# Laying out tokens, caches and states in device memory as the stages read them, with no transposes of inputs on the chip

## The chip, the cores and the metric

One core of one Trainium2 chip runs the whole program: two layers of one inference step, in one launch. The metric is device microseconds of that launch. Work that the host does to lay out arrays before the launch, or to turn outputs after it, is not in the time.

## The reference

256 prompt tokens and 8 sequences of 4 sample tokens (288 rows of 1024) pass through two layers. Cut to what matters here:

```python
def mixer(h, prm, past):
    (q, kc, vc, ks, vs, kw, vw, g_nsa, u, o_pre, if_pre, g_a, g_b) = split_cols(h @ prm['w_in'])
    ...
    pc = past['cmp'][pt].reshape((b, past_len) + past['cmp'].shape[2:])
    psl = past['slc'][pt].reshape((b, past_len) + past['slc'].shape[2:])
    ...
    o_win = window_attn(q, win_all[:, :, 0], win_all[:, :, 1], q_pos, k_pos, table)
    o_cmp, o_sel = nsa_core(q, kc_all, vc_all, ks_all, vs_all, q_pos, table, prm['cmp_pe'], prm['cmp_w1'], prm['cmp_w2'])
    ...
    o_m, (c_new, n_new, m_new), conv_new = mlstm_branch(u, o_pre, if_pre, conv_prev, m_state, ...)
    merged = jax.nn.sigmoid(g_a) * (o_nsa @ prm['w_up_a']) + jax.nn.sigmoid(g_b) * (o_m @ prm['w_up_b'])
    return merged @ prm['w_out'], (new_cmp, new_slc, new_win, c_new, n_new, m_new, conv_new)

def compress(kv, pe, w1, w2):
    blocks = jnp.concatenate([ch[:, :-1], ch[:, 1:]], axis=2) + pe[:, None, :]
    hid = jax.nn.gelu(jnp.einsum('bnlhd,lde->bnhe', blocks, w1))
    return jnp.einsum('bnhe,ed->bnhd', hid, w2)
```

A layer is norm, one wide input projection, two mixers side by side (sparse attention with a compressed, a selected and a window branch; an mLSTM with a short convolution), the merge, an output projection, norm, and a feed-forward: dense in layer 0, the best 2 of 8 experts in layer 1. The sample sequences bring a past: pages of keys and values for the compressed and the selected branch (found through a page table), a window buffer, and the mLSTM's states C, n, m and conv. The new states are outputs.

## The kernel before

Everything is float32 in one large buffer (the arena); each engine's program is written out by hand and waits on semaphores, so the order on an engine is the order of the code. Activations lie with their dimension across the 128 partitions and the 288 tokens along the free axis; a projection is a sum of matmuls over 8 chunks of 128. TensorE's matmuls come from the helper `mm` (line 822), its transposes from `tr` (line 826). ScalarE's copies show as line 1521, its functions as 1518, most of VectorE's two-operand work as 1924. SyncE's queue loads weights, GpSimd's queue loads pages and states and stores results; GpSimd looks up a page's number ahead of each page's load.

The inputs lie in device memory by rows of tokens, so the chip turns them. The places, in order of the program, with the lines of the profile:

- **Start.** After 12 warming matmuls and the two that make the bias rows, TensorE turns the 152 weight vectors (2 transposes) and the tokens (24 transposes into four PSUM banks, lines 851 to 860). ScalarE copies them out to `xT` (1559 to 1562), VectorE weights each chunk (1990), and the query projection starts, 32 matmuls with the 8 of the sum of squares after the first 8. For those 8 ScalarE needs constants of the load `setup_in`, a table load and 8 squares. The constants, the first weights and the tokens come in on SyncE's queue.
- **Convolution state.** 4 transposes after the query projection (899 to 902), copied into `uext` by ScalarE.
- **Compressed pages.** GpSimd loads 8 sequences' pages into `cmpN` (64 loads over two layers, 2716) once the tokens are turned, and later the prompt's own new rows from the output just stored. After the input projections TensorE turns 9 groups of 4 (963 to 973) through two PSUM banks; ScalarE copies out the even groups, VectorE the odd ones (2078), into `kvT2`; a bank is turned into again only when it is copied. In between VectorE shifts the gate rows (2068, 2069: `if_ev`). Then come the 6 transposes of the prompt's keys (`kt_pe`), and the 32 matmuls of `compress`'s first product (986 to 991, 285 columns each).
- **Past keys of the selected and the window branch.** 32 transposes a layer in two halves of 16 (`keys_turned`, 1096), the first half in two parts between the last heads of the prompt's attention, the second after the first sample scores; ScalarE and VectorE copy them to `kTs`. GpSimd loads keys and values of the first four sequences when the compressed groups are turned, the keys of the last four when `hid_pe` is done, their values when the first sample values are done, and the state C between (2776).
- **State n.** One transpose with those of the gate rows (1196).
- **New states.** 6 transposes of n and of the convolution's tail between the last two halves of the merge (1304 to 1311), three copies, four stores.

The query of the first compressed product, as it stands before (line 989):

```python
m = mm(ps[:, 6 + v, 0:285], cw1[:, v, j, :], kvT2[:, v, j % 8, :, j // 8:j // 8 + NC_BLK], j == 0, j == 15)
```

Here the 15 innermost elements lie side by side.

Of the kernel before, what the change touches and what calls it, by code (L numbers as in the profile page):

```python
# [20 lines left out]
P = 128  # L21
# [170 lines left out]
def build(nc, a, outs):  # L192
    with ExitStack() as ctx:
# [55 lines left out]
        cmpN = take(9 * 512, X_at).rearrange("p (s c) -> p s c", s=9)  # L249
# [7 lines left out]
        kvT2 = take(2 * 8 * 19 * 16, Y_at).rearrange("p (v r s y) -> p v r s y", v=2, r=8, s=19)  # L257
        swK = [take(2048, at).rearrange("p (r b g c) -> p r b g c", r=2, b=4, g=2) for at in (X_at, Y_at)]
        C0 = take(NB * MH * 129, Y_at).rearrange("p (b h e) -> p b h e", b=NB, h=MH)
        cvp_at = Y_at + 4096  # L260
        cvp = take(512, cvp_at)
        Z_at = pos[0]
        take(KD * N)
        kTs = take(2048, Z_at).rearrange("p (r b x) -> p r b x", r=2, b=4)
# [21 lines left out]
        nout = take(256, B_at + 2380)  # L286
        stmp = take(132, B_at + 2636)
        nsum = take(129, B_at + 2380)
        cvo = take(512, B_at)
# [11 lines left out]
        nld = take(P)  # L301
# [22 lines left out]
        vrow = take(2 * P, ring0 + 2 * SLOT + 2720)  # L324
# [3 lines left out]
        xtok = take(3 * D, Z_at).rearrange("p (m c) -> p m c", m=3)  # L328
# [35 lines left out]
        mhigh = [alias(f"dense_high_{i}", 2048, Y_at + 2048 * i) for i in range(2)]  # L364
# [114 lines left out]
        def ev(name, per=1):  # L479
# [5 lines left out]
        s_xin, cb_in = ev("x_in"), ev("bias_constants_in", 16)  # L485
# [3 lines left out]
        w8_pe, vt_pe0, xt_pe, bias_pe, bs_pe = ev("setup_tensor", 15).steps(1, 1, 8, 4, 1)  # L489
        warm_ev, w8_ev, bs_ev = ev("setup_vector", 3).steps(1, 1, 1)  # L490
        vt_ev0, xt_ev, bias_ev = ev("setup_scalar", 13).steps(1, 8, 4)
        sq_ev, ss_pe0, var_ev, sd_ev, h_ev = ev("sq_done", KD), ev("sumsq_pe"), ev("var_done"), ev("std_done"), ev("h_done", KD)
        cvp_in, cmp_in = ev("conv_in", 16), ev("cmp_in", 16 * 34)
        q_pe, cv_pe, kv_pe, u_pe, o_pe, if_pe, ct_pe, kt_pe, hid_pe, mqk_pe, kc_pe = ev("mixer_tensor", 43).steps(
            4, 1, 8, 4, 4, 1, 9, 1, 2, 8, 1)
        xg_ev, q_ev, kv_ev, u_ev, cst_ev, uc_d, if_ev, qz_ev = ev("mixer_vector", 26).steps(8, 4, 6, 4, 1, 1, 1, 1)
        cv_ev, gs_ev, o_ev, uc_a, ct_a, kt_ev, lf_a, lf_a2, row_a, hid_ev, kc_a = ev("mixer_scalar", 19).steps(
            1, 1, 4, 1, 5, 1, 1, 1, 1, 2, 1)
        lf_d, ct_d, lf_d2, row_d, c_ev, mqk_ev, hidr_ev, kc_d = ev("compress_vector", 19).steps(1, 4, 1, 1, 2, 8, 1, 1)
# [6 lines left out]
        sw_in = ev("past_in", 28 * 16)  # L506
        skt_pe, skt_a, skt_d = ev("skt_pe", 8), ev("skt_evA", 4), ev("skt_evD", 4)
# [4 lines left out]
        m0_in, c0_in, n0_in = ev("m0_in", 16), ev("c0_in", 16), ev("n0_in", 16)  # L512
# [23 lines left out]
        cp_pe, om_pe, no_pe = ev("mlstm_out_tensor", 6).steps(1, 4, 1)  # L536
# [7 lines left out]
        st_kv, st_state = ev("st_kv", 16 * 12), ev("st_state", 16 * 8)  # L544
# [86 lines left out]
        def compressed(s, v):  # L631

            x = ps[:, 4 + s % 2, 256 * v:256 * v + 256]
            return kvT2[:, v, :, s:18:9, :], x.rearrange("p (h y r) -> p r h y", h=KVH, r=8)

# [4 lines left out]
        def _(sp):  # L640
            sp.dma_start(xtok[:, 0:2, :], a["x_prompt"].rearrange("b (m p) c -> p (b m) c", p=P)).then_inc(s_xin.sem, 16)
            sp.dma_start(xtok[0:NS, 2, :], a["x_sample"].rearrange("b t c -> (b t) c")).then_inc(s_xin.sem, 16)
# [60 lines left out]
            sp.wait_ge(vt_pe0.sem, vt_pe0.at(0))  # L703
# [116 lines left out]
        def _(pe):  # L820
# [30 lines left out]
            pe.wait_ge(s_xin.sem, s_xin.at(0, 80))  # L851
            tr(ps[:, 2, 0:P], vrow[:, 0:P])
            tr(ps[:, 2, P:P + 24], vrow[0:24, P:2 * P]).then_inc(vt_pe0.sem, 1)
            for k in range(KD):
                if k >= 4:
                    pe.wait_ge(xt_ev.sem, xt_ev.at(0, k - 3))
                b = 4 + k % 4
                for m in range(3):
                    i = tr(ps[:, b, m * P:m * P + ROWS[m]], xtok[0:ROWS[m], m, k * P:k * P + P])
                i.then_inc(xt_pe.sem, 1)  # L860
# [21 lines left out]
            for l in range(2):  # L882
# [16 lines left out]
                pe.wait_ge(cvp_in.sem, cvp_in.at(l))  # L899
                for h in range(MH):  # L900
                    m = tr(ps[:, 7, h * 24:h * 24 + 24], cvp[0:24, h * P:h * P + P])
                m.then_inc(cv_pe.sem, 1)

                for f in range(2):
                    for part in range(2):
# [3 lines left out]
                        for m in range(3):  # L909
                            b = (4 + 3 * f + m) % 8  # L910
                            r = slice(m * P, m * P + ROWS[m])
                            if part == 0 and b < 2:
                                pe.wait_ge(q_ev.sem, q_ev.at(l, b + 1))
                            elif part == 0 and b == 7:
                                pe.wait_ge(cv_ev.sem, cv_ev.at(l))
# [47 lines left out]
                pe.wait_ge(cmp_in.sem, cmp_in.at(l))  # L963
                for s in range(9):
                    if s >= 2:
                        taken = ct_a if s % 2 == 0 else ct_d
                        pe.wait_ge(taken.sem, taken.at(l, s // 2))
                    x = cmpN[:, s, :].rearrange("p (u x) -> p u x", u=4)
                    for v in range(2):
                        for h in range(KVH):  # L970
                            o = (v * KVH + h) * P
                            m = tr(ps[:, 4 + s % 2, o:o + P], x[:, v * KVH + h, :])
                    m.then_inc(ct_pe.sem, 1)
# [1919 lines left out]
```

## Time and profile before

| | |
|---|---|
| median of 3 runs | 1577.52 us (1575.74 to 1582.42) |
| profiled execution | span 1578.1 us; no other time is listed for it |
| TensorE busy | 1552.6 us, 98% of the span |
| VectorE, ScalarE, GpSimd busy | 685.9, 407.1, 168.7 us |
| transposes (line 826) | 393 |
| HBM read, written | 402.25 MB, 22.19 MB |

TensorE is busy nearly always, so a time is read from the chain of waits (which work ended each wait) and from the timeline of single stages. A row "x16" of the chain is 16 instructions run one behind another. A float32 matmul is two instructions, a transpose one.

### The profile page before, as it was taken

To read this page: it belongs to the slowest core of one execution; us is meant where nothing else is said; L and a number is where in the kernel's file an instruction comes from. 1 tells how busy PE (TensorE), PEld (TensorE's weight loads), DVE (VectorE), ACT (ScalarE), POOL (GpSimd) and SP (SyncE) were. 2 spreads that over 40 slices of the span, in tenths; PEclk is the share of its full clock that TensorE was granted. 3 is DMA by queue.
4 is the path that set the end of the run, shared out by engine and by line. 5 is a ranking of instruction groups with operands and counts; after the bars stand their busy time and mean duration, and the time that the engine had idled before them with its cause. 6 is when DMAs were issued, how large, how long until landed. Compare 5 with 4: busy or idle time off the path is not lost.

```text
span 1578.1 us, 33276 instructions
## 1 busy us (share of the span) xinstructions
PE 1552.6 (98%) x13884; PEld 1218.2 (77%) x13884; DVE 685.9 (43%) x1617; ACT 407.1 (26%) x852; POOL 168.7 (11%) x239
## 2 busy tenths in 40 slices
PE   9999999999999999999999999999999999999998
PEld 6877776799999978777768477777777777777774
DVE  3563524776654266353364442324242331324235
ACT  3342433253433234343323101011111111010102
POOL 4231012200000043301320100000000000000000
PEclk9999999999999999999999999999999999999999
DMA  9749253555545296524349699999999999999993
GB/s 282 201 149 279 81 134 81 175 176 165 161 154 174 88 235 187 157 81 123 93 135 388 249 364 424 411 420 408 423 407 421 410 416 422 410 425 398 424 422 153
DMA packets 149774, 422.38 MB, mean 268 GB/s; under 512 B 15974, under 2 KB 109446, under 8 KB 124996
## 3 DMA queue, kind: packets, MB, share of 16 engines
q1 hardware_dynamic: 136768, 381.62, 64.9%
q0 software_dynamic: 12448, 38.45, 8.0%
q8 instruction: 109, 1.79, 0.5%
q10 hardware_dynamic: 420, 0.28, 0.1%
q14 instruction: 29, 0.24, 0.0%
HBM read 402.25 MB, written 22.19 MB: 269 GB/s over the span
## 4 chain that ended last, share of the span: by engine, by line
PE 95%; DVE 3%; DVEq 1%; issue 1%; ACT 0%
PE ps L822 92%; PE ps L826 3%; DVE arena L1924 2%; DVEq L2162 1%; DVE arena L2163 0%; DVE arena L2671 0%; DVE arena L2078 0%; ACT arena L1521 0%; ACT arena L1518 0%; DVEq L2172 0%; DVE arena L2069 0%; DVE arena L2068 0%; DVEq L2081 0%; DVE arena L2345 0%; DVE arena L2083 0%
## 5 line engine op out<-in xcount | busy, mean ns | idle before, releaser
L822 PE MATMUL ps<-arena 128*128 128x288 f32 (+17 forms) x2560 | 456.9, 357 | 7.5 <-DVE arena L1924 2.3
L822 PEld LDWEIGHTS ps<-arena 128*128 128x128 f32 (+8 forms) x2560 | 319.6, 166 | 128.3 <-issue 53.5
L822 PE MATMUL ps<-weights_in,item_rows 128*32 128x384 f32 (+1 forms) x4608 | 348.3, 450 | 0.0
L822 PEld LDWEIGHTS ps<-weights_in,item_rows 128*32 128x32 f32 x4608 | 282.0, 110 | 60.0 <-issue 8.2
L1924 DVE TENSOR_TENSOR arena<-arena,ps 96x384 f32<-96x384 f32 (+7 forms) x138 | 66.9, 518 | 466.8 <-ACT arena L1518 439.3
L1518 ACT ACTIVATE arena<-ps 32x384 f32<-32x384 f32 (+5 forms) x174 | 78.4, 451 | 646.9 <-PE ps L822 635.0
L822 PE MATMUL ps<-weights_in,gated 128*32 128x512 f32 x2040 | 240.5, 592 | 0.0
L822 PEld LDWEIGHTS ps<-weights_in,gated 128*32 128x32 f32 x2040 | 128.6, 110 | 79.9 <-issue 76.5
L2589 DVE STREAM_TRANSPOSE gated<-arena 32x192 f32<-32x192 f32 (+1 forms) x384 | 135.2, 352 | 7.7
L822 PE MATMUL ps<-weights_in,item_first 128*32 128x384 f32 x1536 | 132.6, 490 | 1.0 <-issue 0.8
L822 PEld LDWEIGHTS ps<-weights_in,item_first 128*32 128x32 f32 x1536 | 93.1, 111 | 37.2 <-issue 14.3
L1518 ACT ACTIVATE arena<-arena 128x128 f32<-128x128 f32 (+12 forms) x191 | 75.4, 409 | 125.9 <-DVE arena L1924 79.3
L1521 ACT ACTIVATE arena<-ps 128x512 f32<-128x512 f32 (+18 forms) x186 | 75.3, 446 | 123.9 <-PE ps L822 95.5
L822 PE MATMUL ps<-rows_high,ffn_high 128*128 128x288 f32 x352 | 104.6, 297 | 0.0
L822 PE MATMUL ps<-rows_low,ffn_high 128*128 128x288 f32 x352 | 103.8, 295 | 0.0
L822 PE MATMUL ps<-rows_high,ffn_low 128*128 128x288 f32 x352 | 103.5, 294 | 0.0
L1924 DVE TENSOR_TENSOR ffn_low<-ffn_in,ffn_high 128x2048 fp32r<-128x2048 f32 (+1 forms) x34 | 74.8, 2226 | 37.1 <-ACT ffn_high L1521 37.0
L1924 DVE TENSOR_TENSOR arena<-ps,arena 128x256 f32<-128x256 f32 (+8 forms) x104 | 42.5, 425 | 78.1 <-PE ps L822 74.4
L1521 ACT ACTIVATE ffn_high<-ffn_in 128x2048 fp32r<-128x2048 f32 (+1 forms) x34 | 62.0, 1854 | 30.8 <-PE ps L822 30.8
L826 PE MATMUL ps<-arena 128*128 128x128 f32 (+6 forms) x393 | 60.8, 282 | 6.8 <-DVE arena L1924 3.0
L822 PEld LDWEIGHTS ps<-rows_high,ffn_low 128*128 128x128 f32 x352 | 66.3, 188 | 0.0
L822 PEld LDWEIGHTS ps<-rows_low,ffn_high 128*128 128x128 f32 x352 | 66.1, 188 | 0.1
(216 smaller groups left out, 1583.0 us busy)
## 6 DMA issues: line engine op xcount, KB each, us to landing
weights_in<-in_moe_w SPq DMA_DIRECT2D x142, 1536.0 KB, 13.2
weights_in<-in_moe_w SPq DMA_DIRECT2D x48, 1024.0 KB, 12.8
ffn_in<-in_ffn_w SPq DMA_DIRECT2D x30, 1024.0 KB, 7.7
arena<-in_w_in SPq DMA_DIRECT2D x32, 384.0 KB, 4.0
arena<-in_w_out SPq DMA_DIRECT2D x16, 384.0 KB, 3.7
token_slots<-arena SPq DMA_DIRECT2D x13, 384.0 KB, 7.2
dense_in<-in_w_in SPq DMA_DIRECT2D x8, 594.0 KB, 6.9
arena<-in_cache_cmp POOLq DMA_DIRECT2D x64, 64.0 KB, 6.7
```

The costliest lines, as they stand in the source:

```text
L822: return nc.tensor.matmul(out, lhsT, rhs, start=start, stop=stop)
L826: return nc.tensor.transpose(out, x, ident[0:k, 0:k])
L1518: return nc.scalar.activation(out, x, f, **kw)
L1521: return nc.scalar.activation(out, x, ACT.Copy, scale=scale)
L1924: return V.tensor_tensor(out, x, y, op)
L2162: dve.drain()
L2589: i = V.transpose(gT[c % 2][part, 0:CHW[c] // P, rows], gm[rows, 0:CHW[c]].rearrange("p (f x) -> p f x", x=P)[:, :, part])
```

## The change

The host writes each input as its reader wants it, and turns two outputs back. On the chip:

- tokens come as one array by dimension, in two loads straight into `xT`; the weight vectors come turned;
- the convolution state comes by dimension; ScalarE copies it from SBUF;
- each compressed page comes by dimension, one load a page straight into the place from which `compress` reads; `kvT2` is now ordered (group, block row, position), so the 15 elements that the product reads side by side before now lie 8 floats apart; the prompt's own rows are still turned, 4 transposes instead of 36, and ScalarE alone copies them;
- keys of the selected pages and of the window come turned, straight into two buffers `kTs`; the loads of keys, of values and of C move on GpSimd's queue to other waits;
- state n comes by dimension, and the new n and convolution tail are stored by dimension, two stores instead of four.

```diff
-            sp.dma_start(xtok[:, 0:2, :], a["x_prompt"].rearrange("b (m p) c -> p (b m) c", p=P)).then_inc(s_xin.sem, 16)
-            sp.dma_start(xtok[0:NS, 2, :], a["x_sample"].rearrange("b t c -> (b t) c")).then_inc(s_xin.sem, 16)
+            for i in range(2):
+                sp.dma_start(xT[:, 4 * i:4 * i + 4, :], a["x"][:, 4 * i:4 * i + 4, :]).then_inc(x_in[i].sem, 16)
...
-            pe.wait_ge(s_xin.sem, s_xin.at(0, 80))
-            tr(ps[:, 2, 0:P], vrow[:, 0:P])
-            tr(ps[:, 2, P:P + 24], vrow[0:24, P:2 * P]).then_inc(vt_pe0.sem, 1)
-            for k in range(KD):
...
-                    i = tr(ps[:, b, m * P:m * P + ROWS[m]], xtok[0:ROWS[m], m, k * P:k * P + P])
-                i.then_inc(xt_pe.sem, 1)
...
-                pe.wait_ge(cvp_in.sem, cvp_in.at(l))
-                for h in range(MH):
-                    m = tr(ps[:, 7, h * 24:h * 24 + 24], cvp[0:24, h * P:h * P + P])
-                m.then_inc(cv_pe.sem, 1)
...
-                pe.wait_ge(cmp_in.sem, cmp_in.at(l))
-                for s in range(9):
...
-                            m = tr(ps[:, 4 + s % 2, o:o + P], x[:, v * KVH + h, :])
-                    m.then_inc(ct_pe.sem, 1)
+                pe.wait_ge(s_xin.sem, s_xin.at(0, 32))
+                pe.wait_ge(cmpr_in.sem, cmpr_in.at(l))
+                for u in range(4):
+                    m = tr(ps[:, 4, u * P:u * P + P], cmpN[:, u * P:u * P + P])
+                m.then_inc(ct_pe.sem, 1)
...
+                pe.wait_ge(cmp_in.sem, cmp_in.at(l))
                 pe.wait_ge(ct_a.sem, ct_a.at(l))
-                pe.wait_ge(ct_d.sem, ct_d.at(l))
+                pe.wait_ge(if_ev.sem, if_ev.at(l))
                 for v in range(2):
                     for j in range(16):
-                        m = mm(ps[:, 6 + v, 0:285], cw1[:, v, j, :], kvT2[:, v, j % 8, :, j // 8:j // 8 + NC_BLK],
+                        m = mm(ps[:, 6 + v, 0:285], cw1[:, v, j, :], kvT2[:, 19 * v:19 * v + 19, j // 8:j // 8 + NC_BLK, j % 8],
...
-                    if p == 8:
...
-                        keys_turned(0, 0, 8)
                     if 1 <= p < 9:
                         turn(p - 1)
-                    if p == 9:
-                        keys_turned(0, 8, 16)
...
-                pe.wait_ge(skt_a.sem, skt_a.at(l, 2))
-                pe.wait_ge(skt_d.sem, skt_d.at(l, 2))
+                pe.wait_ge(sk_in.sem, sk_in.at(l))
                 sample_scores(0)
-                keys_turned(1)
...
-                pe.wait_ge(n0_in.sem, n0_in.at(l))
-                tr(ps[:, 6, 416:448], nld[0:NS, :]).then_inc(rt_pe.sem, 1)
...
-                        tr(ps[0:NS, 3, 0:P], C0[:, :, :, 128:129].rearrange("p b h e -> p (b h e)"))
-                        tr(ps[0:MH, 3, P:2 * P], Cp[:, :, 128:129].rearrange("p h e -> p (h e)"))
-                        for h in range(MH):
-                            m = tr(ps[0:27, 6, h * P:h * P + P], cstage[:, h, :])
-                        m.then_inc(no_pe.sem, 1)
...
-                    pool.wait_ge(xt_pe.sem, xt_pe.at(0, 8))
+                    pool.wait_ge(x_in[1].sem, x_in[1].at(0))
                 for b in range(NB):
                     for g in range(2):
-                        src = pairs(page(l, "cache_cmp", b, g))
-                        for q in range(2):
-                            pool.dma_start(cmpQ[64 * g:64 * g + 64, b, :, q, :], src[:, q]).then_inc(cmp_in.sem, 16)
+                        src = page(l, "cache_cmp", b, g).rearrange("p (u x) -> p u x", u=4)
+                        pool.dma_start(kvU[:, :, b, 64 * g:64 * g + 64], src).then_inc(cmp_in.sem, 16)
...
+                pool.wait_ge(o_pe.sem, o_pe.at(l))
+                keys(1)
                 pool.wait_ge(hid_pe.sem, hid_pe.at(l))
-                second_four(swK[1], 0)
+                keys(0)
+                values(0)
...
-                pool.wait_ge(skt_pe.sem, skt_pe.at(l))
+                pool.wait_ge(ss_pe.sem, ss_pe.at(l))
                 pool.dma_start(C0[:, :, :, 0:MD].rearrange("p b h e -> p (b h) e"),
...
                 pool.wait_ge(spv_pe.sem, spv_pe.at(l, 1))
-                second_four(swV, P)
+                values(1)
```

`keys(t)` and `values(t)` each load eight half pages (64 KB, one look-up of a page's number ahead of each) and four sequences' part of the window (512 KB).

How the order moves on TensorE, in its program for layer 0, at two places. First, between the gate projection (rows of 36x288) and `compress`'s product (rows of 128x285); `mixer_scalar` and `compress_vector` are the semaphores of the copies by ScalarE and VectorE. Before:

```order
L822 MATMUL ps<-arena 36x288 [waits mixer_vector,weights_in_1]
L826 MATMUL ps<-arena 128x128 [waits cmp_in]
L826 MATMUL ps<-arena 128x128 x7
L826 MATMUL ps<-arena 128x128 [waits mixer_scalar]
L826 MATMUL ps<-arena 128x128 x3
L826 MATMUL ps<-arena 128x128 [waits compress_vector]
...
L826 MATMUL ps<-arena 128x128 [waits mixer_vector,mixer_scalar]
L826 MATMUL ps<-arena 128x32 x2
L822 MATMUL ps<-arena 128x285 [waits compress_vector,mixer_scalar,weights_in_2]
```

Now:

```order
L813 MATMUL ps<-arena 36x288 [waits mixer_vector,weights_in_1]
L817 MATMUL ps<-arena 128x128 [waits cmp_rows_in,small_in]
L817 MATMUL ps<-arena 128x128 x3
L817 MATMUL ps<-arena 128x128 [waits mixer_vector,mixer_scalar]
L817 MATMUL ps<-arena 128x32 x2
L813 MATMUL ps<-arena 128x285 [waits mixer_scalar,mixer_vector,cmp_in,weights_in_2]
```

The seven waits for copies between the groups are gone with their groups; the wait for the pages (`cmp_in`) has moved down to the product. Second, around the last heads of the prompt's attention (rows of 64x128 are its values) and the first sample scores (32x256). Before:

```order
L826 MATMUL ps<-arena 128x128 [waits scores_taken,channel_gate_ev,past_in]
L826 MATMUL ps<-arena 128x128 x7
L826 MATMUL ps<-arena 128x128 [waits probsT_ev,probs_gated]
L822 MATMUL ps<-arena 64x128 x9
L826 MATMUL ps<-arena 128x128 x8
L822 MATMUL ps<-arena 128x288 [waits channel_gate_ev,half_in_2,on_ev]
L822 MATMUL ps<-arena 32x256 [waits skt_evA,skt_evD,probsT_ev,mixer_vector]
L826 MATMUL ps<-arena 128x128 x16
L822 MATMUL ps<-arena 32x256 [waits s_taken,skt_evD,skt_evA]
```

Now:

```order
L817 MATMUL ps<-arena 128x128 [waits probsT_ev,probs_gated]
L813 MATMUL ps<-arena 64x128 x9
L813 MATMUL ps<-arena 128x288 [waits channel_gate_ev,half_in_2,on_ev]
L813 MATMUL ps<-arena 32x256 [waits past_keys_in,probsT_ev,mixer_vector]
L813 MATMUL ps<-arena 32x256 [waits s_taken]
```

The runs of 8, 8 and 16 transposes are gone, and the sample scores wait for a load instead of for copies.

## Rows read from the trace of the kernel before

**Rows 1.** The page: shares of the chain that ended last, by engine

```profile
PE 95%; DVE 3%; DVEq 1%; issue 1%; ACT 0%
```

**Rows 2.** The chain of waits: start us, us, engine, tile, line; from the start on

```profile
10.78 6.35 PE ps L826 x26
17.13 20.86 PE ps L822 x80
37.99 0.35 PE ps L826 x4
38.34 59.27 PE ps L822 x390
```

**Rows 3.** DMA issues of the first 5 us: count, KB each, us to landing

```profile
arena<-in_w_in SPq DMA_DIRECT2D x1, 512.0 KB, 10.5
...
arena<-in_router SPq DMA_DIRECT2D x1, 32.0 KB, 12.7
```

**Rows 4.** Timeline of the start: start us, us, engine, line, op

```profile
2.01 1.82 SPq L646 DMA_DIRECT2D arena<-in_w_in  x3
...
4.43 0.45 SPq L698 DMA_DIRECT2D arena<-in_router  x1
...
18.66 1.27 POOL L2716 DMA_DIRECT2D arena<-in_cache_cmp  x2 [8.75 <-issue]
...
18.89 2.87 ACT L1518 ACTIVATE arena<-arena 128x1 f32<-128x1 f32 x9
```

**Rows 5.** Busy time by stretch: PE, PEld, DVE, ACT, POOL, granted clock, DMA share, GB/s

```profile
17.00:24.00 7.00, 7.00 (x24) 5.28 (x24) 0.63 (x3) 4.56 (x11) 3.85 (x7) 0.81 1.06 360
24.00:31.00 7.00, 7.00 (x30) 5.51 (x29) 3.94 (x6) 1.32 (x3) 4.76 (x8) 1.00 1.08 273
```

**Rows 6.** The chain of waits at `compress`'s product, both layers

```profile
105.23 26.46 PE ps L822 x128
...
566.90 53.80 PE ps L822 x368
...
628.33 26.46 PE ps L822 x128
```

**Rows 7.** Timeline ahead of that product, layer 0

```profile
98.22 0.66 ACT L1521 ACTIVATE arena<-ps 128x256 f32<-128x256 f32 x2 [1.70 <-PE ps L826]
98.23 0.51 DVE L2069 TENSOR_SCALAR arena<-ps,arena 4x288 f32<-4x288 f32 x1
```

**Rows 8.** The chain of waits at the end of the prompt's attention, layer 0

```profile
196.40 1.29 PE ps L822 x20
...
198.88 7.27 PE ps L822 x62
206.15 1.78 PE ps L826 x16
```

**Rows 9.** Timeline of the same stretch and of the sample values, layer 0

```profile
194.55 1.09 ACT L1521 ACTIVATE arena<-ps 128x512 f32<-128x512 f32 x2 [2.55 <-PE ps L822]
...
208.24 1.69 POOL L2776 DMA_DIRECT2D arena<-in_state_C  x1 [66.42 <-PE ps L826]
...
230.46 0.90 POOL L2744 DMA_DIRECT2D arena<-in_cache_win  x1
...
236.36 0.15 PEld L822 LDWEIGHTS ps<-arena 64*32 64x32 f32 x8 [0.20 <-issue]
```

**Rows 10.** Timeline of VectorE at the end of the merge, layer 0

```profile
303.31 1.22 DVE L1924 TENSOR_TENSOR out_low<-arena,out_high 128x1024 fp32r<-128x1024 f32 x1
...
304.63 0.45 DVE L2345 SCALAR_TENSOR_TENSOR arena<-arena,ps 128x288 f32<-128x288 f32 x1
```

**Rows 11.** Groups of TensorE by form: count, busy us, mean ns of one, idle before

```profile
L822 PE MATMUL ps<-arena 128*128 128x285 f32 x128 | 31.2, 404 | 0.2
...
L822 PE MATMUL ps<-arena 128*128 128x60 f32 x8 | 1.1, 297 | 0.0
```

**Rows 12.** DMA issues at 230 us, layer 0: the last load of the second values

```profile
arena<-in_cache_win POOLq DMA_DIRECT2D x1, 512.0 KB, 5.0
```

More of the change, by code:

```diff
@@ L300, in build @@
         gS = take(6).rearrange("p (m c) -> p m c", m=2)
-        nld = take(P)
+        nld = take(NS)
+        take(P - NS)
         ssum = take(12).rearrange("p (m h) -> p m h", m=3)
@@ L363, in build @@
         mlow = [alias(f"dense_low_{i}", 4096, ring0 + i * SLOT) for i in range(3)]
-        mhigh = [alias(f"dense_high_{i}", 2048, Y_at + 2048 * i) for i in range(2)]
+        mhigh = [alias(f"dense_high_{i}", 2048, Y_at + 256 + 2048 * i) for i in range(2)]
         mTh, mTl = ([t[:, i, :] for j in range(2) for t in (alias(f"dense_rows_{n}_{j}", 4 * N, at + 4 * N * j)[:, :].rearrange(
@@ L1094, in values @@
                                 m.then_inc(pv_pe.sem, 1)
-                def keys_turned(t, first=0, end=16):
-                    for i in range(first, end):
-                        r, b, g = i // 8, (i // 2) % 4, i % 2
-                        m = tr(ps[:, 2 + i // 4, (i % 4) * P:(i % 4) * P + P], swK[t][:, r, b, g, :])
-                        if i % 4 == 3:
-                            m.then_inc(skt_pe.sem, 1)
                 pe.wait_ge(kc_d.sem, kc_d.at(l))
@@ L1585, in _ @@
                 fn(ucT[:, :, :], ucT[:, :, :], ACT.Silu).then_inc(uc_a.sem, 1)
-                for s in range(0, 9, 2):
-                    act.wait_ge(ct_pe.sem, ct_pe.at(l, s + 1))
-                    for v in range(2):
-                        dst, x = compressed(s, v)
-                        i = copy(dst, x)
-                    i.then_inc(ct_a.sem, 1)
+                act.wait_ge(ct_pe.sem, ct_pe.at(l))
+                for v in range(2):
+                    i = copy(kvU[:, 2 * v:2 * v + 2, 8, :],
+                             ps[:, 4, 256 * v:256 * v + 256].rearrange("p (h x) -> p h x", h=KVH))
+                i.then_inc(ct_a.sem, 1)
                 act.wait_ge(kt_pe.sem, kt_pe.at(l))
@@ L1653, in _ @@
                     copy(oNT[:, :, q * P:q * P + P], ps[:, q, :].rearrange("p (g x) -> p g x", g=G)).then_inc(on_ev.sem, 1)
-                def keys_turned(t):
-                    for i in range(2):
-                        act.wait_ge(skt_pe.sem, skt_pe.at(l, 4 * t + i + 1))
-                        copy(kTs[:, 0, 2 * i:2 * i + 2, :], ps[:, 2 + i, :].rearrange("p (b x) -> p b x", b=2)
-                             ).then_inc(skt_a.sem, 1)
                 def sample_exp(t):
@@ L2755, in _, with keys @@
-                window(swK[0], 0, 0)
-                window(swV, 0, P)
-                def second_four(dst, o):
-                    for b in range(4, 8):
-                        for g in range(2):
-                            pool.dma_start(dst[:, 0, b - 4, g, :], page(l, "cache_slc", b, g)[:, o:o + P]).then_inc(sw_in.sem, 16)
-                    window(dst, 1, o)
+                def keys(t):
+                    for b in range(4):
+                        for g in range(2):
+                            pool.dma_start(kTs[t][:, 0, b, P * g:P * g + P], page(l, "cache_slc", 4 * t + b, g)[0]
+                                           ).then_inc(sk_in.sem, 16)
+                    pool.dma_start(kTs[t][:, 1, :, :], a["win_keys"][l, 4 * t:4 * t + 4].rearrange("b p x -> p b x")
+                                   ).then_inc(sk_in.sem, 16)
@@ new lines, in values @@
+                def values(t):
+                    for b in range(4):
+                        for g in range(2):
+                            pool.dma_start(swV[:, 0, b, g, :], page(l, "cache_slc", 4 * t + b, g)[1]).then_inc(sv_in[t].sem, 16)
+                    pool.dma_start(swV[:, 1, :, :, :].rearrange("p b g c -> p (b g) c"),
+                                   a["cache_win"][l][4 * t:4 * t + 4, :, P:2 * P].rearrange("b (g p) c -> p (b g) c", p=P)
+                                   ).then_inc(sv_in[t].sem, 16)
@@ L2891 @@
     r = run_bass_kernel_spmd(nc, [feeds], core_ids=[0])
-    return tuple(r.results[0]["out_" + n].reshape(s) for (n, _), s in zip(OUTS, RETURN_SHAPES))
+    y = {n: r.results[0]["out_" + n] for n, _ in OUTS}
+    n = by_dim(y["n"].reshape(2, P, NS + MH))
+    conv = y["conv"].reshape(2, P, MH, NB + 1, 3).transpose(3, 0, 4, 2, 1)
+    y["s_n"], y["p_n"] = n[:, 0:NS], n[:, NS:NS + MH]
+    y["p_conv"], y["s_conv"] = conv[0], conv[1:].transpose(1, 0, 2, 3, 4)
+    return tuple(y[n].reshape(s) for n, s in RETURN_SHAPES.items())
```

213 lines of the change are left out of this document (80 added, 133 removed).

## The prediction

> **What bounds the kernel now.** I read the chain of waits first, since TensorE is busy 98% of the span and a busy share tells nothing where all of it is busy. 95% of the chain is TensorE [rows 1]: what leaves TensorE's program shortens the time by what it takes there, unless another engine or a load was going to release the next matmul anyway. So I went through the places of the change one by one: the chain for what each takes, the timeline for who would release TensorE there instead, and the loads' landings for the start, where weights and constants come in while the engines wait. The reader should see three kinds of place: transposes that run back to back (all of their time counts), transposes that wait for copies between them (the waits count too), and transposes that fill a wait (they count for nothing).
>
> The sum is made against the profiled execution's 1578.1 us, its span, beside which no other time is listed; the median of the runs, 1577.5, is 0.6 lower.
>
> **Convolution state.** Four transposes stand on the chain for 0.35 us [rows 2]; ScalarE's copy is the same from SBUF. Twice: **0.70**.
>
> **Compressed pages.** The gate projection ends at 38.34 + 59.27 = 97.61, the product starts at 105.23: 7.62 us; in layer 1, 566.90 + 53.80 = 620.70 to 628.33, 7.63 [rows 2, 6]. Now four transposes are left, ended by the time that the first four were; ScalarE's two copies after those ran from 98.22 to 98.88, and VectorE's second gate row, the other wait of the product, from 98.23 to 98.74 [rows 7]. The six transposes of the keys fit in beside them. So the product can start at about 98.95, and 105.23 - 98.95 = 6.28 us go. Twice: **12.56**. The gate rows, exponentials and the first GELU behind these copies move up by about as much as the product, so none of them becomes late.
>
> **Past keys, first half.** Eight transposes stand before the last heads' turn, eight after it. 16 in a run take 1.78 us, 0.11 each [rows 8]. Without the first eight (0.9 us) the turn could come 0.9 earlier, but the values behind it need ScalarE's copies, which end at 194.55 + 1.09 = 195.64; the values start at 196.40 now and at about 195.8 then: 0.58 [rows 8, 9]. The second eight fill a wait: the last values wait for two more copies, and start 198.88 - 196.40 = 2.5 us after those before them [rows 8], with or without transposes between; I cost them at nothing, and their cover is these copies. Twice: **1.16**. Ends: 0, and all sixteen, 1.78 a layer.
>
> **Past keys, second half.** 16 transposes in one run between the first sample scores and a gate tile, 1.78 us [rows 8]. The second scores then need the first to be copied out, for which the gate tile between them (16 passes of some 0.24) leaves time. All of it counts. Twice: **3.56**.
>
> **State n and the new states.** One transpose of n a layer, 0.11 by the same row: **0.2** for two. The six of the new states I cost at nothing: VectorE makes a low part of weights from 303.31 to 304.53 and only then, at 304.63, the last merged tile, for which TensorE waits [rows 10]; without the six, TensorE waits longer for the same tile. Ends: 0, and six times 0.11, 1.3 for both layers. If ScalarE's two small copies, now behind two more tiles, run late, a low part of output weights is 0.5 late, still ahead of its matmuls.
>
> **Start.** Here 26 transposes take 6.35 us from 10.78 [rows 2], but their end is not the only thing awaited. The last of three issues of the first weights starts at about 3.3 (2.01 + 1.82 less one issue) and lands 10.5 later, at 13.8 [rows 3, 4]: the query projection starts there and not at 17.13, 3.3 us sooner. Its ninth matmul begins the sum of squares and needs the setup loads, landed at 4.43 + 12.7 = 17.1 [rows 3, 4], then a table load, 1.3 us (in the row for 18.89 it has just ended), and a square, 2.87 / 9 = 0.3 [rows 4]: 18.7. The first 16 passes run partly at the lower of the two clocks (1.2 of 2.4 GHz): in the stretch to 24 us a pass takes 7.00 / 24 = 0.29 us at a granted 0.81, after it 7.00 / 30 = 0.23 at 1.00 [rows 5]. TensorE did transposes with gaps between them before the clock fell; now it does nothing from 10.8 to 13.8, so I expect no better clock there. If the low stretch ends where it ends now, near 19.6, the first 16 passes end at about 20.5 where they ended at about 22.1: 1.6 us. GpSimd now starts on the pages when the tokens have landed, at about 10 (TensorE begins to turn them at 10.78), instead of at 18.66 [rows 2, 4], and the pages share the transfers with the constants. Bounds for that: a 128 KB page takes one issue, half of 1.27 [rows 4], and a look-up, an estimated 0.5, so it asks 114 GB/s of the 360 that the next stretch moves [rows 5]; the 4.6 us of setup loads left when the first page arrives, at an estimated 12.5, become 4.6 x 360 / 246 = 6.7 and end at 19.2, the first square comes at 20.8, 0.3 behind TensorE. If the pages take half of the transfers, the 4.6 become 9.2, the setup ends at 21.7, the first square comes at 23.3 and the start loses 1.2. I take the first, nearer to what GpSimd can issue: **1.2**. Ends: 3.4, if constants and clock come early (22.1 - 18.7), and -1.2.
>
> The Trainium skill (DMA: Bandwidth & Descriptors, Queues, rings and completion order) says that each transfer engine takes packets in turn from the queues that have work for it, which would be the half; by it the sum would come out at 1561.1. No row here has pages beside constants, so it is the second rival below.
>
> **GpSimd's moves.** A layer has 52 page and window issues instead of 60: 16 instead of 32 for the compressed pages, 36 instead of 28 for keys and values; no issue waits for a turn any more. Keys of the last four start at `o_pe`, keys and values of the first four at the product's end, some 80 us before the first sample scores; the 8 more issues, at 0.64 and a look-up some 9 us, lie in GpSimd's idle 66 us before C [rows 4, 9]. Without that cover the sample scores would wait for them. C now waits for the second scores, and overlaps the second values; their last load is issued at 230.46 and lands 5.0 later, at 235.5, 0.9 ahead of the matmuls at 236.36 [rows 9, 12]. That margin is thin and stays as it is: both ends hang on the first sample values, and C has landed by then.
>
> **Sum.** 0.70 + 12.56 + 1.16 + 3.56 + 0.2 + 1.2 = 19.4 us; 1578.1 - 19.4 = 1558.7, and I forecast **1558.5**. The ends of the terms (start -2.4 or +2.2, first half -1.2 or +2.4, new states +1.3) and one stretch of low clock more or less (6.8 us at half, 3.4) give the forecast its own range, 1552 to 1565.
>
> **Rivals.** *The product reads slower.* The one thing that gets a worse layout is the moving operand of `compress`'s 32 matmuls: elements that lay side by side lie 32 bytes apart. 128 passes of 285 columns take 31.2 us, 0.244 each [rows 11]. Before, the only form read in wide steps is the bias tiles' 128x60, 64 bytes apart: 8 passes in 1.1 us, 0.14 each, where 60 columns at the pace of the 285 would need 0.05 [rows 11]. So the price lies between nothing and 2.7 times, with loading weights (which fills 0.1 of such a short pass) the likelier reason for the row; I take nothing. At twice the time a pass, between the bounds, the product costs 128 x 0.244 = 31.2 us more: 1558.7 + 31.2 = 1590, **slower**. It decides from 19.4 / 128 = 0.15 us a pass, 1.6 times: below that the change still gains. For it speaks that no row excludes it. Against it, that reading has slack: the 390 passes before the gate projection's end, most of 288 or 396 columns, take 59.27 / 390 = 0.15 each, at most 0.53 ns a column [rows 2], where a pass of 285 takes 0.86 ns a column. The Trainium skill (Advanced Engine Details and Errata, Memory Cachelines) says that SBUF is read in lines of 16 bytes, and that a step which meets another line at each element pays. By that rule the change would lose at this place; how much no run here shows.
>
> *Loads later than their cover.* The start loses 1.2, and the thin margin of the second values breaks by 2 a layer: 19.4 - 2.4 - 4 = 13 gained, 1565, still faster. For it speaks the share of transfers, over 1.0 in both stretches [rows 5].
>
> *The transposes were no bound.* If at the pages TensorE is held by something else, say the prompt's own rows landing late, half of the 12.56 goes, and with late loads some 8 us of gain are left: 1570, no difference to speak of. Against it stands that in both layers the waits in that place are the copies that go.
>
> **Chances.** Forecast 0.72; late loads 0.10; slower reading 0.11; no bound 0.07. 0.5%, some 8 us, is about what a measurement of this kernel can tell from no change. Faster: 0.72 + 0.10 = 0.82; within: 0.07; slower: 0.11. Eight in ten: the forecast with late loads and the edge of the last case, without the slow reading: 1551 to 1571.
>
> **What would show it.** Right: 217 transposes instead of 393 (26 and twice 75 less); the product starting about 1.3 us after the gate projection, a gate tile right behind the first sample scores, passes of 285 columns still at 0.24. Wrong: those passes longer, a wait of the sum of squares for `setup_in` past 22 us, or a wait of TensorE for `past_values_in`.

## The result, and the profile after

The changed kernel is slower, by 1.2%. Its median is 1598.64 us (4 runs, 1592.05 to 1600.59) against 1578.06 (4 runs) before: a ratio of 1.012, 95% interval 1.0099 to 1.014. On another chip it was 1.0147 (1.0122 to 1.0171). The profiled execution has a span of 1590.5 us, 12.4 more than the profiled one of before.

Read first TensorE's groups by form. These are the two of the changed kernel that bear on the forecast; busy time, mean ns of one (with its pipeline), idle time before:

```profile
L813 PE MATMUL ps<-arena 128*128 128x285 f32 x128 | 65.9, 691 | 0.5 <-ACT arena L1465 0.5
L817 PE MATMUL ps<-arena 128*128 128x128 f32 x172 | 29.9, 282 | 5.4 <-DVE arena L1852 3.4 <-ACT arena L1465 1.7 <-DMA arena<-out_p_cmp 0.3
```

The large transposes went from 317 to 172 and their busy time from 51.5 us to 29.9. Everything that was to be removed is gone: 217 transposes are left, as forecast. But the 128 passes of `compress`'s first product take 65.9 us instead of 31.2 [rows 11]: 0.515 each instead of 0.244, 34.7 us in all. That alone is more than the change saves.

The chain of waits of the changed kernel (start us, us, what) shows the places, in layer 0 and then in layer 1:

```profile
33.02 8.70 DMA arena<-bias_scratch
41.77 53.31 PE ps L813 x350
95.12 0.64 PE ps L817 x4
95.78 0.67 ACT arena L1465 x2
96.70 43.81 PE ps L813 x128
...
200.43 1.29 PE ps L813 x20
201.76 0.61 ACT arena L1465
202.51 1.12 PE ps L817 x8
...
613.12 14.01 DMA arena<-out_p_cmp
627.26 0.64 PE ps L817 x4
627.92 0.67 ACT arena L1465 x2
628.84 43.81 PE ps L813 x128
```

The product now starts at 96.70 instead of 105.23, so at this point the change is 8.5 us ahead. The row of 128 passes that begins there (64 of the product, 64 behind it) takes 43.81 us instead of 26.46 [rows 6], and the change is 8.8 behind. The same happens in layer 1.

Worked out from the two chains, place by place:

| place | forecast gain | measured |
|---|---|---|
| start | 1.2 | 2.2 (97.61 - 95.08 = 2.5, less 0.35 of the convolution state) |
| convolution state | 0.70 | 0.70 |
| compressed pages | 12.56 | 11.9 (6.0 and 5.9; 0.2 of the latter lies in the projections just ahead) |
| past keys, first half | 1.16 | 0.0 |
| past keys, second half | 3.56 | 3.4 (1.69 a layer) |
| state n, new states | 0.2 | 0.3 |
| the product's reading | 0 | -34.7 |
| sum | 19.4 | -16.2 |

The profiled run was 12.4 us slower and not 16.2. Of the 3.8 us between, 2.4 lie in the expert stage, which took 672.5 us in this profile of before, but 669.9 in its second profile and 670.2 in the changed kernel. Most of the rest is the granted clock outside the start: it stood at its lower level for 10.2 us in the changed kernel and for 13.7 in the profile of before (the last microseconds left out), and half of the difference is 1.7. Second profiles of both kernels bear the table out. Less half of such stretches, the spans of before are 1571.3 (with those 2.4) and 1568.2, those of the changed kernel 1585.3 and 1584.1: 15 to 17 us apart. The other runs of the changed kernel had mean clocks of 0.987 to 0.989 against 0.994 in the profiled one, and its time of 1592.05 is 6.6 us below the median. That is a second story, told below.

### The profile page after: what moved, and what is told of

Its sections match the earlier page's. It is cut to its first block, busy times and chain, and to the rows that moved or that the text cites. A ratio compares the mean times of both kernels' runs of the same rounds, so it can differ in the third digit from the quotient of the medians.

```text
span 1590.5 us, 32857 instructions
## 1 busy us (share of the span) xinstructions
PE 1560.4 (98%) x13708; PEld 964.6 (61%) x13708; DVE 674.7 (42%) x1593; ACT 392.5 (25%) x816; POOL 159.3 (10%) x219
## 4 chain that ended last, share of the span: by engine, by line
PE 91%; DVE 3%; DMA 2%; SPq 1%; DVEq 1%; issue 1%; ACT 1%; POOL 1%; ACTq 0%
PE ps L813 90%; DVE arena L1852 2%; PE ps L817 2%; DMA arena<-out_p_cmp 1%; SPq L700 1%; DVEq L2082 1%; DMA arena<-bias_scratch 1%; DVE arena L2083 0%; DMA bias_scratch<-arena 0%; ACT arena L1465 0%; POOL out_s_win L2638 0%; DVE arena L2582 0%; ACT arena L1462 0%; SPq L702 0%; DVE dense_low L1852 0%
## 5 line engine op out<-in xcount | busy, mean ns | idle before, releaser
L813 PE MATMUL ps<-arena 128*128 128x288 f32 (+17 forms) x2560 | 490.2, 371 | 12.7 <-ACT arena L1465 4.2
L813 PE MATMUL ps<-weights_in,item_rows 128*32 128x384 f32 (+1 forms) x4608 | 335.0, 450 | 0.0
L813 PEld LDWEIGHTS ps<-weights_in,item_rows 128*32 128x32 f32 x4608 | 149.8, 110 | 187.4 <-issue 155.8
L813 PE MATMUL ps<-weights_in,gated 128*32 128x512 f32 x2040 | 224.4, 592 | 0.0
L813 PEld LDWEIGHTS ps<-weights_in,gated 128*32 128x32 f32 x2040 | 66.2, 110 | 144.3 <-issue 142.2
L813 PE MATMUL ps<-weights_in,item_first 128*32 128x384 f32 x1536 | 127.1, 491 | 0.3 <-DVE item_first L2390 0.3
L813 PEld LDWEIGHTS ps<-weights_in,item_first 128*32 128x32 f32 x1536 | 50.0, 111 | 76.5 <-issue 76.0
L1465 ACT ACTIVATE arena<-ps 128x512 f32<-128x512 f32 (+12 forms) x143 | 60.2, 458 | 108.1 <-PE ps L813 97.9
L813 PEld LDWEIGHTS ps<-rows_high,ffn_high 128*128 128x128 f32 x352 | 66.0, 187 | 0.1
```

The source lines that it names most:

```text
L813: return nc.tensor.matmul(out, lhsT, rhs, start=start, stop=stop)
L1465: return nc.scalar.activation(out, x, ACT.Copy, scale=scale)
```

## Experiments

"Theory 1" is that the step between elements costs; "theory 2" that something else at this place does.

**Elements side by side.** Only the operand's address changes (the product then reads other numbers):

```diff
-m = mm(ps[:, 6 + v, 0:285], cw1[:, v, j, :], kvT2[:, 19 * v:19 * v + 19, j // 8:j // 8 + NC_BLK, j % 8],
+x = kvT2[:, 19 * v, j // 8, j % 8:j % 8 + 1]
+m = mm(ps[:, 6 + v, 0:285], cw1[:, v, j, :], bass.AP(x.tensor, x.offset, [x.ap[0], [P, 19], [1, NC_BLK]]),
```

> The changed kernel, but each of the compressed product's matmuls reads 15 elements that lie side by side in each of its 19 groups (other elements than the reference's, as many of them; the groups stay 128 floats apart). Theory 1, the step of 32 bytes between elements is what costs: the 128 passes of 285 columns go back from 0.515 us to 0.244, 34.7 us in all, and the profiled time from 1590.5 to about 1556, 0.986 of before. Theory 2, the step is not it (the groups that lie further apart, or what else the new layout brings to this place): the passes stay near 0.5 and the time near 1590.

Its group of the product in TensorE's groups by form:

```profile
L813 PE MATMUL ps<-arena 128*128 128x285 f32 x128 | 32.2, 411 | 0.5 <-ACT arena L1466 0.5
```

32.2 us: theory 1, and theory 2 has fallen. The experts have as many passes here as in the changed kernel, so the total can be read. The profiled span is 1559.7, 3.7 above the 1556 expected, with 20.5 us at the lower clock instead of 13.7 (3.4 us more, at half speed); the median is 1566.34, a ratio of 0.9928 (0.9912 to 0.9943), with mean granted clocks of 0.987 to 0.991.

**The step alone, in the kernel before.**

```diff
-m = mm(ps[:, 6 + v, 0:285], cw1[:, v, j, :], kvT2[:, v, j % 8, :, j // 8:j // 8 + NC_BLK],
+x = kvT2[:, v, 0, 0, j:j + 1]
+m = mm(ps[:, 6 + v, 0:285], cw1[:, v, j, :], bass.AP(x.tensor, x.offset, [x.ap[0], [P, 19], [8, NC_BLK]]),
```

> The kernel before with all its transposes and copies, only the product's operand read in steps of 8 floats, groups 128 floats apart (other elements than the reference's, as many). Theory 1: 128 passes at 0.515 instead of 0.244, so 1578 + 34.7 = about 1613, 1.022 of before. Theory 2: the step alone does nothing, 1578.

Its group by form, with all 317 transposes and the old loads still there:

```profile
L822 PE MATMUL ps<-arena 128*128 128x285 f32 x128 | 65.9, 691 | 0.2
```

65.9 us again, the same as in the changed kernel: the step is enough. The total, 1709 us, isn't read: the other numbers reach the router too, and the expert stage has more work (3456 passes of 128x384 instead of 3072). The stage's row answers the question, the total does not.

**Other steps.** The changed kernel with another step in each half of the product (and another start): 1 and 2 floats in layer 0, 4 and 16 in layer 1.

> The changed kernel, with another step between the 15 elements in each half of the product: 2 and 4 floats in layer 0, 16 and 1... as coded: 1 float (layer 0, first half), 2 floats (layer 0, second half), 4 floats (layer 1, first half), 16 floats (layer 1, second half); other elements than the reference's, as many. Theory 1 with a price by 16-byte lines: 0.244 us a pass at 1 float, about 0.38 at 2 (two elements a line), 0.515 at 4 and at 16 (one element a line, as at 8); about 1577 in all. Theory 1 with a price by distance: 0.515 only from 8 floats on, and more than that at 16. Theory 2: 0.515 in all four halves.

The two rows of the chain that begin with the product:

```profile
97.19 27.39 PE ps L813 x128
...
612.62 42.77 PE ps L813 x128
```

With a step of 1 in both halves this row takes 26.96 us, with 8 in both 43.81. A window of the first half of layer 1 alone, by form:

```profile
L813 PE MATMUL ps<-arena 128*128 128x285 f32 x32 | 16.5, 690 | 0.3 <-ACT arena L1467 0.3
```

So 1 and 2 together cost 0.4 more than two halves of 1, and a step of two floats is almost free: some 0.26 us a pass, not the 0.38 expected. 4 and 16 together cost 1.0 less than two halves of 8; the passes of the first half (step 4) take 0.516 each, those of the second (step 16) 15.5 / 32 = 0.48. The price is no price by distance: it is there from 4 floats on, and grows no further. Nor is it a price for each line of 16 bytes that is touched, the theory by which 0.38 was expected. No run has a step of 3 floats, and why 16 comes out 7% below 8 stays open. The total isn't read here either.

The Trainium skill (Advanced Engine Details and Errata, Memory Cachelines) says that SBUF has lines of 16 bytes and that at least two hits on a line are needed to hide the memory's latency. The trace agrees: two float32 elements a line cost 0.4 us in 32 passes, one a line doubles the pass (0.244 to 0.515).

**The reading repaired.** The host orders a page's rows so that its 8 block rows lie side by side. A page is still one load in pieces of 256 bytes. A run of 15 now crosses a page's border, so the product takes all 16 columns of a group, and the second half of `j` is added one column further left; the sixteenth column is never read.

```diff
-kvT2 = take(38 * P, X_at).rearrange("p (s y r) -> p s y r", s=38, r=8)
+kvT2 = take(38 * P, X_at).rearrange("p (s g r y) -> p s g r y", s=38, g=2, r=8)
...
-for j in range(16):
-    m = mm(ps[:, 6 + v, 0:285], cw1[:, v, j, :], kvT2[:, 19 * v:19 * v + 19, j // 8:j // 8 + NC_BLK, j % 8], j == 0, j == 15)
+for i in range(16):
+    j = (i + 8) % 16
+    o = 1 - j // 8
+    m = mm(ps[:, 6 + v, o:o + 304], cw1[:, v, j, :], kvT2[:, 19 * v:19 * v + 19, :, j % 8, :], i == 0, i == 15)
+    if i == 0:
+        mm(ps[:, 6 + v, 304:305], cw1[:, v, j, :], kvT2[:, 0, 0, 0, 0:1], False, False)
```

> The changed kernel with the rows of a page ordered by the host so that the 8 block rows of a page lie side by side; the product then reads runs of 8 floats, 16 columns a group instead of 15 (304 a pass, the sixteenth never read; the second half of the rows is added one column further left). Theory 1: a pass takes 0.244 x 304 / 285 = 0.26 us, 33.7 for all with four small extra passes; 1590.5 - 65.9 + 33.7 + about 0.6 for four smaller copies a layer = 1559, 0.988 of before: the forecast of the change without its slow reading. Theory 2: near 1590.

Its group of the product by form:

```profile
L813 PE MATMUL ps<-arena 128*128 128x304 f32 x128 | 34.1, 423 | 0.8 <-ACT arena L1468 0.8
```

34.1 us for passes of 304 columns, as expected. The median is 1564.78, a ratio of **0.9915** (0.9901 to 0.9929): faster than both kernels, and 6 us short of the 1559 expected. The mean clocks were 0.985 to 0.991, where nine runs of before beside it had 0.990 to 0.995. The 1559 was reckoned from a span, and the profiled span is 1572.7, 13.7 more. This profile has 44.4 us at the lower clock where the changed kernel's first has 13.7; half of the difference, 15.4 us, covers what is missing. So two questions were left: the start, and the clock.

**The start: pages beside bias rows.** SyncE's eight issues of bias rows (`bias_scratch`) took 5.50 us from 18.93 in the profile of before. In the changed kernel the same eight took 11.42 us, while GpSimd's queue had 42.6% of the transfer engines' time between 20 and 30 us instead of 18.3%, and TensorE waited 1.3 us for the last of them. The Trainium skill (DMA: Bandwidth & Descriptors, Queues, rings and completion order) says that a transfer engine takes packets in turn from the queues that have work. The 42.6% is near the half that two queues would get by that, an estimate. Here the pages of the repaired version wait for the sum of squares:

```diff
-pool.wait_ge(x_in[1].sem, x_in[1].at(0))
+pool.wait_ge(var_ev.sem, var_ev.at(0))
```

> The version with runs of 8, with GpSimd's first page held until VectorE has taken the sum of squares (some 23 us) instead of until the tokens have landed (10 us). If the pages take transfers from the bias rows that TensorE waits for (1.3 us of idle ahead of the first 128x512 pass), SyncE issues those eight loads in about 6 us instead of 11, the wait goes, and the time falls by 1 to 3 us from 1564.8. If the bias rows are slow by themselves, the wait stays and the time too.

SyncE's issues of bias rows in the changed kernel (count, min, median and max ns, first and last start):

```profile
L700 SPq DMA_DIRECT2D arena<-bias_scratch x8: 768/1349/2310, 18.7 to 28.7; - x8
```

The same in the version with held pages:

```profile
L700 SPq DMA_DIRECT2D arena<-bias_scratch x8: 432/449/482, 17.8 to 21.3; - x8
```

The issues are three times as fast and the wait is gone; the product starts at 93.40 instead of 96.47 in the repaired version. Yet the median is 1569.12 (0.993, 0.9905 to 0.9955): not faster. Both were run again on one chip:

> The version with runs of 8 once more, on the same chip as its neighbours: about 1565, 0.991 to 0.993 of before.

> The version with runs of 8 and the pages held, on the same chip as the one without: its start is 3 us shorter in the profile, so 1562 if nothing is given back. If the lower clock takes it back, as the mean clock of the first ten runs (0.984 to 0.993) suggests, the two are alike.

1568.1 (8 runs) without and 1564.24 (6 runs) with held pages. Over all chips it is 14 runs with a median of 1565.6 against 16 with 1565.8. The profiles say why. With held pages the product begins at 93.40 where the start has no low clock, at 95.57 with 3.4 us of it, and at 96.59 with 6.8 (in a later version, below). Without held pages it begins at 96.5 to 97.0 whether the clock was low for 3.4 us or for 6.8, since the wait for bias rows fills what the clock leaves. So at like clock the held pages are worth about 1 us, or nothing. The 3 us belong to a start without low clock; no profile without held pages has one, so that much is worked out and not shown. The kernel before has this wait too: 2.2 us in its second profile, whose start has no low clock.

**The clock: which kernels lose it.** Second profiles of both kernels (theories A and B are told in their expectations):

> The kernel before once more, for a second profile: where the granted clock falls to its lower level, and for how long. The first profile has 20.4 us of it ahead of the last microseconds (at 13, 132, 658 and 876). If it is much the same here, theory A (the changed kernels lose clock that the kernel before does not) has a place to look; if the stretches move about by as much as between the changed kernels, theory B (chance) stands.

> The changed kernel once more, for a second profile. Its first profile was the fastest of four runs (1592, the others 1597 to 1601) with a mean clock of 0.994 against 0.987 to 0.989. Theory A and B both: some 20 us more of the lower clock where this run is a slow one; the product's passes stay at 0.515 us.

Before: the lower clock stands at 132, 658 and 876 us in both profiles, behind the product and at the start of the experts, and never near the merge. The second profile of the changed kernel has it at 284 to 291, behind the mLSTM, where the merge begins, and again at 820, at the merge of layer 1; the first has it at 287 to 290 alone. All ten profiles of kernels without the keys' transposes have a low stretch at the merge of layer 0, beginning between 267 and 288 us (3.4 to 13.7 us long), with or without the slow reading. Theory A says that what was removed from TensorE brings this, theory B that it is chance or the whole of the denser program.

Two versions put transposes of a constant back, to see whether the removed work has to do with it. First 32 a layer in the pages' place:

> The version with runs of 8, with 32 transposes a layer of a constant put back on TensorE where the pages' transposes stood, with no waits between them (their result is overwritten). Their own price by rows: 64 x 0.11 = 7.0 us. Theory A (without the transposes the clock is granted less): the mean clock comes back from 0.989 to about 0.993 and the time moves by about 1 us only. Theory B: the clock stays at 0.989 and the time is 7 us more, near 1572.

1574.44 (ratio 0.9979, 0.996 to 0.9998), clock 0.985 to 0.991: 8.8 us above the 1565.6 of the version without them, where 7.0 was their price, and no clock comes back. Theory A fell for these. Then 16 a layer in the place of the second half of the keys, in the repaired version:

```diff
 sample_scores(0)
+for i in range(16):
+    tr(ps[:, 2 + i // 4, (i % 4) * P:(i % 4) * P + P], ident)
```

> The version with runs of 8, with 16 transposes a layer of a constant put back on TensorE where the second half of the keys was turned (their result is overwritten). Their own price is 2 x 1.78 = 3.6 us. Theory A (without these transposes the clock falls later, ahead of the merge): the lower clock from about 267 us, which all six profiles of kernels without them show and both of the kernel before do not, goes in the profile, and the time is at most that of the version with runs of 8 beside it. Theory B (chance, or the whole of the denser program): the lower clock stays there and the time is 3 to 4 us more.

Five runs with clocks of 0.990 to 0.994, and a median of **1564.06** (0.9911, 0.9892 to 0.9929) against 1568.1 of its neighbour, eight runs at 0.985 to 0.991. The low stretch in its profile is 6.8 us instead of 13.7, not gone as theory A had it. So it was repeated in two other programs, with the changed kernel itself as a neighbour:

> Runs of 8, pages held, and the 16 transposes a layer of a constant where the second half of the keys was turned. Theory A (these transposes pay for themselves through the granted clock): mean clock 0.992 to 0.994 in nearly all runs instead of 0.984 to 0.994, and, with the 3 us of the held pages, about 1561, below both neighbours with one of the two alone (1564 each). Theory B: clock as with pages held alone, 1565.8 + 3.6 = 1569.

> The changed kernel as it is, product in steps of 8 floats, with only these 16 transposes a layer added. Theory A: mean clock 0.992 to 0.994 and 1593 to 1595 although 3.6 us of work were added, below the changed kernel beside it (1597 to 1600). Theory B: 3.6 us more than the changed kernel beside it.

> The changed kernel again on the same chip: 1592 to 1601, clock 0.987 to 0.994, for the comparison with the row above.

Busy times by stretch. The columns are the stretch, its length, then PE, PEld, DVE, ACT and POOL busy (x instructions), the granted clock, the DMA share and GB/s. First the changed kernel as it is:

```profile
264.00:274.00 10.00, 10.00 (x76) 6.58 (x76) 5.70 (x26) 4.42 (x17) 3.82 (x2) 1.00 0.01 2
274.00:284.00 10.00, 10.00 (x54) 7.84 (x50) 4.77 (x20) 3.03 (x17) 1.96 (x1) 1.00 0.32 106
284.00:294.00 10.00, 9.34 (x29) 5.43 (x28) 5.47 (x15) 0.00 (x0) 1.90 (x1) 0.70 0.01 2
294.00:304.00 10.00, 10.00 (x24) 6.11 (x23) 3.52 (x8) 0.88 (x2) 2.68 (x2) 0.61 0.22 70
```

The same stretches of the changed kernel with the 16 transposes:

```profile
264.00:274.00 10.00, 10.00 (x77) 6.56 (x76) 5.71 (x26) 4.36 (x17) 3.77 (x2) 1.00 0.00 0
274.00:284.00 10.00, 10.00 (x54) 7.81 (x50) 4.79 (x20) 3.03 (x17) 1.96 (x1) 1.00 0.33 107
284.00:294.00 10.00, 9.34 (x38) 5.56 (x37) 6.63 (x18) 0.44 (x1) 2.62 (x2) 1.00 0.00 0
294.00:304.00 10.00, 10.00 (x39) 6.74 (x38) 6.40 (x16) 1.33 (x3) 1.97 (x2) 1.00 0.53 175
```

For 20 us TensorE does the same in both, and then one falls to 0.70 and 0.61 and the other does not: 13.7 us at half speed against none. At the merge of layer 1 both have 6.8. The changed kernel with 3.6 us of idle work added takes 1598.07 us at clocks of 0.991 to 0.992, without it 1600.06 at 0.985 to 0.989. The version with held pages and the transposes has clocks of 0.990 to 0.994 and no low stretch at the merge, but 1566.3 us where theory A said 1561: in its profile the start had 6.8 us of low clock, which this start, without its wait, can't hide. The mean clocks, with these transposes against without, are 0.992 against 0.987 in the changed kernel (four runs each), 0.993 against 0.988 in the repaired one (five and eight), 0.992 against 0.989 with held pages (six and sixteen): the mean is higher three times out of three, though the third compares different chips and its ranges overlap (0.990 to 0.994 against 0.984 to 0.994).

By profiles, a low stretch at the merge of layer 0 stands in ten of ten without these transposes and in one of six with them, real or put back. In layer 1 it stands in seven of ten and in two of six, one of them the kernel before with the slow reading. So in these profiles they make the stretch rarer, and do not decide it everywhere.

That the time falls is not shown, since the intervals overlap. Less half of the low clock outside the start, the profiles with the transposes put back are 2.8 and 3.8 us longer than their neighbours (1555.6 against 1552.8, 1587.7 against 1583.9): their own price is there, and the clock gives it back. So taking away the 3.6 us of the second half buys nothing measurable here. Why 16 transposes some 70 us earlier matter is not settled: no run tells whether it is what they do, or only where they shift the stages behind them.

## Why the prediction was wrong

- **The product's reading** is the step that failed: "So the price lies between nothing and 2.7 times ...; I take nothing." It is 2.1 times, 0.515 us a pass, and theory 1 holds with 1.0 us at most for anything else at the place (32.2 instead of 31.2 us with the step taken away). The prediction had this as its first rival, with 31.2 us at twice the time a pass and 1590 in all, and gave it 0.11. That its 1590 meets the profiled 1590.5 is luck: the reading cost 34.7 us, the other places gave 18.5 instead of 19.4, and 3.8 us of experts and clock made up for both. Two arguments against it were weak. The slack taken from wider passes (at most 0.53 ns a column, where a pass of 285 takes 0.86) could hide 0.33 ns a column; the price was 0.271 / 285 = 0.95. Those passes are also of another kind: most are float32r passes that read neighbours (0.18 us at 396 columns, 0.13 at 288), and the 16 float32 passes of 288 among them take 0.24 us each, as the product's do. And the bias tiles, the one row with a wide step, 0.14 us where 0.05 would do [rows 11], were put down to loading weights, which no row separated. A row that speaks for the loss and a rule that speaks for it should have had more weight than a possible excuse, at an edit that nothing else covers: 128 passes on a chain that is 95% TensorE.
- **Compressed pages**: right, 11.9 of 12.56. The product starts 1.62 us behind the gate projection in layer 0, 1.90 in layer 1. In layer 1 the turn of the prompt's own rows begins 0.14 us after their landing, at 627.13, and TensorE's wait for them is 0.3 us: the next thing that would be late is there already.
- **Second half of the keys, convolution state**: right on the path, 3.4 of 3.56 and 0.70. In the medians the first of them is not to be found, as told under the clock.
- **First half of the keys**: 0 instead of 1.16. The step "without the first eight (0.9 us) the turn could come 0.9 earlier" failed: the turn behind them waits for ScalarE's copy of 0.61 us, which ends at 202.37, 0.65 after the values' passes. Those eight transposes filled a wait just as the other eight did.
- **New states**: 0.2 in layer 1, where both merges ran at full clock, within the ends.
- **Start**: 2.2 instead of 1.2 (its own steps give 22.1 - 20.8 = 1.3), within the ends, by other steps. Without transposes the first projection after the queries starts 4.0 us earlier (34.26 for 38.27), the setup loads land at 17.0 and not later, ScalarE's table load of 1.3 us, which the prediction put behind them, isn't there (the one at 2.99 serves), and 1.3 us are lost again to the bias rows, which nothing in the prediction named. The low clock that the prediction held fixed there moves: 6.8 us and none in the two profiles of before, 3.4 in those of the changed kernel. Little of it reaches the product, which begins at 105.23 and 104.86 in before. The rival of late loads had the right queue, pages beside SyncE's loads, and the wrong load: what came late was not the constants but what is next in line.
- **Values of the last four**: the thin margin held in the changed kernel; no wait of TensorE for them is among its waits. In three profiles of its later versions it does not hold: TensorE waits 0.3, 0.8 and 1.2 us for that load of the window, once in layer 0 and twice in layer 1.

## What to carry to other kernels

A layout that saves a turn is paid for at its reader: look at the innermost step of every matmul's moving operand. In float32 two elements in each 16 bytes are nearly free (0.4 us in 32 passes), one is twice the time, and a host order that keeps runs of 8 costs nothing more on the way in (a page lands after 6.6 us instead of 6.7, median). Price the reading by itself, on the stage's own rows, before taking the gain of what was removed. And when work leaves an engine that is never idle, look at its granted clock afterwards, over many runs: here 3.4 us of saved transposes were not to be found in the medians.

## What the runs showed of the hardware that was not expected

- The moving operand's step is a price with two levels. A pass of 285 columns takes 0.244 us side by side, about 0.26 with a step of 2 floats, 0.515 at 4 and at 8, 0.48 at 16.
- Runs that lie 128 floats apart instead of 16 and begin at any float cost 32.2 instead of 31.2 us for the 128 passes: 3%.
- The granted clock of the repaired version differs from run to run, 0.985 to 0.991 in 14 runs on two chips, and the time with it, 1561.8 to 1574.3 us. The kernel before lies at 0.989 to 0.996. Between versions some 10 us apart, the clock of each run has to be read beside its time.
- SyncE's issue of a load of bias rows takes 0.45 us (median) when the pages are held and 1.35 beside them; in the kernel before, whose pages start later, 0.47.
